# The second modulation group of the first layer, moved from the opening stage into the projection stage

## The edit

Group 1 leaves the opening and joins group 2 in the projection's ring. Its pieces 0 to 2 are multiplied in the first tile, 3 to 5 in the second and 6 and 7 in the third, each time between the tile's second sum of squares and the product with `fold`. Since its sum holds bank 7 through all three tiles, both sums of squares now use bank 6, and each waits for the root taken from the one before. TensorE's loop over the tiles becomes three written-out passes. Behind the tiles come group 1's transposes, then group 2's products; ScalarE and VectorE take group 1 in front of group 2, behind what they do for the last tile.

```diff
@@ start
-        mod = Modulation(st, g, io, 0, [0, 1], room=[room[:, i] for i in range(2)])
+        mod = Modulation(st, g, io, 0, [0], room=[room[:, i] for i in range(2)])
...
-                mod.scalar(act, 1)
...
-                for i, k0, k1 in ((1, 0, 3), (2, 3, 6)):
-                    mod.tensor(pe, 1, k0, k1)
+                for i in (1, 2):
                     for u in range(3):
                         turn_block(i, u)
-                mod.tensor(pe, 1, 6, KD)
-                mod.turn(pe, 1)
...
-                mod.vector(dve, 1)
@@ mla_project
-        mod = Modulation(st, g, io, 0, [2], room=[m.wo_whole[:, i] for i in range(2)])
+        mod = Modulation(st, g, io, 0, [1, 2], room=[m.wo_whole[:, i] for i in range(2)])
...
-                with pe.Fori(0, NT) as i:
+                for i in range(NT):
...
                         pe.wait_ge(sq, NM * i + n1)
+                        if i + j:
+                            pe.wait_ge(rt, 2 * i + j)
                         for n in range(n0, n1):
-                            last = pe.matmul(PS[:, 6 + j, 0:TILE], g.ones[:], sqr[:, n, :], start=(n == n0), stop=(n == n1 - 1))
+                            last = pe.matmul(PS[:, 6, 0:TILE], g.ones[:], sqr[:, n, :], start=(n == n0), stop=(n == n1 - 1))
...
                     sum_up(1, KQ, NM)
+                    mod.tensor(pe, 0, 3 * i, min(3 * i + 3, KD))
                     pe.wait_ge(kc_ok, i + 1)
                     pe.matmul(PS[:, NM, 0:TILE], g.fold[:], kc[:], start=True, stop=True).then_inc(fold, 1)
...
                 pe.wait_ge(rt, 2 * NT)
-                mod.tensor(pe, 0)
+                mod.turn(pe, 0)
+                mod.tensor(pe, 1)
...
-                mod.turn(pe, 0)
+                mod.turn(pe, 1)
...
-                        act.activation(root[:, j, :], PS[:, 6 + j, 0:TILE], ACT.Sqrt, scale=1.0 / width,
+                        act.activation(root[:, j, :], PS[:, 6, 0:TILE], ACT.Sqrt, scale=1.0 / width,
...
                 mod.scalar(act, 0)
+                mod.scalar(act, 1)
...
+                mod.vector(dve, 0)
                 dve.wait_ge(tp, 2)
                 dve.tensor_copy(outs[:], PS[:, 0, 0:KVR + ROPE]).then_inc(out_ok, 1)
-                mod.vector(dve, 0)
+                mod.vector(dve, 1)
```

## What the kernel has to compute

```python
def modulation(cond, w_mod, b_mod):
    m = jax.nn.silu(cond) @ w_mod + b_mod        # (2 conditions x 1024) @ (1024 x 6144)
    return jnp.split(m, N_MOD, axis=-1)          # shift1, scale1, gate1, shift2, scale2, gate2
...
sh1s, sc1s, g1s, sh2s, sc2s, g2s = modulation(c[:, None, :], w_mod[l], b_mod[l])
hs = rms_norm(xs, norm1_g[l]) * (1.0 + sc1s) + sh1s
...
def mla_project(h, w_dq, q_norm_g, w_uq, w_dkv, kv_norm_g):
    q = (rms_norm(h @ w_dq, q_norm_g) @ w_uq).reshape(b, l, MLA_HEADS, QK_NOPE + QK_ROPE)
    kv = h @ w_dkv
    ckv = rms_norm(kv[..., :KV_LORA], kv_norm_g)
...
xs = xs + g1s * os_                              # gate1 and shift2 are first used behind the attention
```

## Where the time went without the edit

| what | value |
|---|---|
| time, median of 3 runs | 3777.27 us (3777.0 to 3778.39) |
| the profiled execution's own time | 3773.32 us |
| its span | 3771.7 us |
| TensorE busy over the span | 3478.3 us, 92% |
| opening, from the start to the projection's first transfer | 66.3 us |
| 38 to 45 us: TensorE busy, granted clock | 4.91 of 7 us, 0.59 |
| 119 to 153 us (projection): TensorE busy, granted clock | 34.00 of 34 us, 1.00 |
| 186 to 206 us (its end and what follows): TensorE busy, granted clock | 11.63 of 20 us, 0.70 |

### Its profile

How to read it: one execution, slowest core, us unless ns; L and a number is a source line. 1 busy time by engine, 2 the same in 40 slices (tenths; PEclk the granted TensorE clock), 3 DMA queues, 4 the chain that set the end, 5 groups by cost and what they waited for, 6 DMA issues and landing times. The chain is left out here.

```text
span 3771.7 us, 58702 instructions
## 1 busy us (share of the span) xinstructions
PE 3478.3 (92%) x23311; PEld 2979.6 (79%) x23311; DVE 1406.6 (37%) x2339; ACT 1177.4 (31%) x1927; POOL 1107.8 (29%) x758
## 2 busy tenths in 40 slices
PE   5989999996999999996999899897998599999995
PEld 3578888873999999996999888665554599999995
DVE  2246656545111111113444355587443411111112
ACT  3134444421222222223222211564221122222222
POOL 0100000000455555542001111786000255555552
PEclk8999999997999999998999999998998799999998
DMA  8020000137888888884223466655441588888885
GB/s 316 21 66 10 11 10 7 35 118 305 290 288 290 288 290 289 290 287 135 84 82 104 145 233 227 244 182 205 151 162 73 199 290 289 289 289 289 289 289 186
DMA packets 333251, 720.96 MB, mean 191 GB/s; under 512 B 24525, under 2 KB 82338, under 8 KB 314978
## 3 DMA queue, kind: packets, MB, share of 16 engines
q1 hardware_dynamic: 306112, 641.61, 47.1%
q0 software_dynamic: 25504, 73.15, 6.6%
q10 hardware_dynamic: 1538, 4.85, 0.3%
HBM read 621.63 MB, written 97.94 MB: 191 GB/s over the span
## 5 line engine op out<-in xcount | busy, mean ns | idle before, releaser
L1662 POOL TENSOR_TENSOR moe_wd_lo<-moe_wd,moe_wd_hi 128x2048 fp32r<-128x2048 f32 x128 | 575.6, 4527 | 23.7 <-ACT moe_wd_hi L1763 22.9
L1721 PE MATMUL banks<-moe_xT,mix_wg 128*128 128x144 f32 x4096 | 522.1, 287 | 3.4 <-DVE moe_xT L1800 1.8
L1721 PEld LDWEIGHTS banks<-moe_xT,mix_wg 128*128 128x128 f32 x4096 | 514.6, 191 | 6.8 <-issue 4.1
L1721 PE MATMUL banks<-moe_xT,mix_wu 128*128 128x144 f32 x4096 | 517.5, 286 | 0.0
L1721 PEld LDWEIGHTS banks<-moe_xT,mix_wu 128*128 128x128 f32 x4096 | 508.2, 190 | 0.0
L1825 DVE TENSOR_TENSOR moe_hid_p<-moe_sg,banks 128x96 f32<-128x96 f32 (+1 forms) x96 | 23.3, 243 | 934.8 <-ACT moe_sg L1779 934.8
L1763 ACT CAST moe_wd_hi<-moe_wd 128x2048 fp32r<-128x2048 f32 x128 | 236.6, 1897 | 36.6 <-DMA moe_wd<-in_moe_w_down 36.2
L99 PE MATMUL banks<-h_hi,conv_w_hi 128*128 128x384 f32 x576 | 195.1, 339 | 11.9 <-DVE conv_w_lo L2042 11.9
L99 PE MATMUL banks<-moe_wd_hi,moe_hid_hi 128*128 128x512 f32 x512 | 205.8, 402 | 0.0
L101 PE MATMUL banks<-moe_wd_hi,moe_hid_lo 128*128 128x512 f32 x512 | 202.5, 395 | 0.0
L100 PE MATMUL banks<-moe_wd_lo,moe_hid_hi 128*128 128x512 f32 x512 | 202.5, 395 | 0.0
(11 more groups left out here) (492 smaller groups left out, 7112.9 us busy)
## 6 DMA issues: line engine op xcount, KB each, us to landing
mix_wg<-in_moe_w_gate SPq DMA_DIRECT2D x64, 2048.0 KB, 8.0
mix_wu<-in_moe_w_up SPq DMA_DIRECT2D x64, 2048.0 KB, 13.1
moe_wd<-in_moe_w_down SPq DMA_DIRECT2D x64, 2048.0 KB, 18.5
d_hin<-ssmz_h SPq DMA_DIRECT2D x18, 1024.0 KB, 6.3
ssd_hin<-d_hin SPq DMA_DIRECT2D x18, 1024.0 KB, 8.0
ssd_x<-d_xs SPq DMA_DIRECT2D x17, 1024.0 KB, 10.0
topk_m_w<-in_w_mod SPq DMA_DIRECT2D x16, 1024.0 KB, 7.9
room<-d_xs SPq DMA_DIRECT2D x16, 1024.0 KB, 5.7
```

Source lines behind the costliest of these rows:

```text
L1662: pool.tensor_tensor(wd_lo[:, half, ks], wd[:, half, ks], wd_hi[:, half, ks].bitcast(F32), ALU.subtract).then_inc(dlo_ok, 1)
L1721: last = pe.matmul(PS[:, bank, CAP * (f - a):CAP * (f - a + 1)], w[:, f // 4, k, P * (f % 4):P * (f % 4) + P], xT[:, k, :], start=(k == 0) ...
```

## Expected

Bounds: gapless TensorE in the projection; transfers, VectorE and ScalarE in the opening. The delayed refill gave +14 to +15 us, already including the products' 6.9 and the opening's 1; forecast 3791 us, range 3785 to 3796.

## On the chip

Change in run time: +0.5%.

| what | before | after |
|---|---|---|
| median of 5 runs | 3778.39 us (3777.0 to 3779.23) | 3795.9 us (3795.0 to 3797.33) |
| ratio | | 1.005, interval 1.004 to 1.0061 |
| span of the profiled execution | 3771.7 us | 3795.7 us |
| projection stage, first transfer to the next stage's first transfer | 66.27 to 199.94: 133.67 us | 67.72 to 222.38: 154.66 us |
| start of the next stage (attention) | 199.94 us | 222.38 us |

What follows compares the result with a forecast made beforehand.

Steps and rivals of the forecast that it cites:

- products in the projection are paid in full, 6.9 us: Projection stage, TensorE without a gap: eight added pieces at about 0.87 us each cost 6.9 us, all on its path.
- the opening gives 1 us back: Opening: second group's last VectorE work ends at 65.36 us, ScalarE's last transposes at 63.64; at most 1.7 us, 1 taken.
- the third group would have to wait, and start near 195: Behind the tiles: third group's products wait for the second group's row copy; first product at 195.2 us instead of 181.09.
- the refill keeps its 12.5 us and the stage's end its distance behind it: Projection's tail: four-piece ring refill, 12.5 us, runs from 197 to 209.5, some 14.8 us later; the stage's end follows.
- The way in which it would have ended not slower: Opening reads 8 MB less, input lands 5 us sooner, refill takes 9 us: 3783 us; chance within 0.2% 0.10, faster 0.03.

## Looking back

### Why the prediction was right in kind and short in size

**The main cause.** The move put the second group's end on the only path there was behind the tiles. TensorE may not multiply the third group before the second group's row is copied out of the shared bank; ScalarE takes that copy behind the last tile's casts; and the ring's last four buffers are filled only from the third group's own products on. In the trace TensorE idles 7.54 us for the copy and the third group's first product comes at 199.60 us, not 181.09; the part behind the tiles grew from 18.87 to 31.33 us, which is 12.46 of the 20.99 us that the stage grew; the other 8.53 lie in the tiles. Three kernels that each take one part away show it. With the copy alone moved in front of the casts, the kernel took 3786.13 us, 11.2 above the kernel before on the same chip. With that copy left late but the last four pieces not read, it was 5.8 above. With the second group's products left out of the tiles and the rest kept, it was 11.6 above. The changed kernel itself was 17.5 us above on the chip of the first result and 19.5 on the chip where the products were left out; on the chip of the other two it was not run.

**That products in the projection are paid in full, 6.9 us: right in kind, 1 us short.** The three tiles grew by 3.58, 2.91 and 2.04 us, 8.53 in all. Leaving the products out took 7.9 us away from that stretch of the first trace, and 8.0 us of time on one chip (3793.77 against 3785.82 us). In a second trace of the changed kernel the three tiles had grown by 7.8 us only, so some 0.7 us of the 8.53 vary from one execution to another. In the second and third tile the growth is the estimate for three and for two pieces (2.6 and 1.7 us) and 0.3 us more each time; what the 0.3 us are is not shown.

**That the opening gives 1 us back: not seen.** The step took the end of the second group's last work (65.36 us) against the end of ScalarE's transposed blocks (63.64), and allowed for a lower clock. In the trace the projection started 1.45 us later, of which 1.19 us are the input's last third, landed at 35.16 instead of 33.97. With the opening changed alone the time was 3775.12 us against 3774.96, a ratio of 1.0 (0.999 to 1.001); this interval is nearly 4 us wide to each side, so it does not exclude a gain of 1 us. What ends the opening without the second group is the transposes' own chain: ScalarE's last block ended at 66.85 us in the changed kernel against 63.64 before, 2.0 us more than the later landing explains (0.8 in the second trace). These transposes run slower when nothing is multiplied between them: the last 24 took 5.38 us with a granted clock of 0.52, and 2.84 us at 1.00 when resident pieces were multiplied once more in front of them. The Trainium skill says of this, in "TensorE: Matmul & The Clock Gate", section "What's actually happening", that the default state is throttled and activity releases it; the trace agrees, with 4.50 us for those 24 transposes in the changed kernel and 2.84 before. What that clock is worth in time is open: between the two kernels that differ in it the opening's end moved by 0.5 us against the landing, the medians of ten executions by 2.0. How the input's last third landed, from 33.97 to 35.71 us over the eight traces, moved the projection's start by as much. From that landing to the projection's start it was 32.30 us before and 31.27 to 32.56 in the seven traces without the second group in the opening, so part of the 1 us may be there and be lost in the landing. Why the only trace with the second group's reads has the earliest landing is not shown.

**That the third group would have to wait, and start near 195: right, at 199.60.** The wait was read from the casts' end, and the lag from the `fold`'s end to the first product, 8.55 us, is nearly what the forecast's figures give (8.2). The 4.4 us of difference are the opening (2.45 between the forecast and the trace), the tiles (1.6) and 0.35 of the copy and transposes behind the casts, which took 1.64 us where 1.3 were put.

**That the refill keeps its 12.5 us and the stage's end its distance behind it: the mis-sized term, and the step that failed.** The forecast took both over from the kernel before: 12.5 us from the first order of the refill to the last piece's product, and 5.2 from there to the next stage, 17.7 us together. In the changed kernel they took 14.35 us (201.60 to 215.95) and 6.43, so 20.8 us, and in its second trace 13.98 and 6.42, so 20.4. The order of events there is this. Before, TensorE came to the third group at full clock and gave the buffers back at 0.87 us each. Now it comes from 7.54 us of idle time, gives the first at 1.8 us each, and the last four orders spread over 4 us instead of 3; the last piece and the transposes behind it run at the lower clock. That the slower start is what lengthens the refill is argued, not shown. Two kernels with the projection left as it was took 12.43 and 5.20 us, and 13.54 and 6.41, their four orders all within 3 us. So up to 2.3 of the 3.1 us can also come without any pause, and taking the refill from one trace as a fixed length was the mistake.

Against the first trace, whose next stage starts 22.4 us later where 14.8 were forecast, the terms that were short are the opening (2.45 us), the refill (1.85), the tiles (1.6) and the refill's end (1.2), with 0.5 in small. Against the second trace, where it starts 20.7 us later, they are 1.8, 1.5, 0.9 and 1.2, with 0.55 in small. The forecast of 3791 us also lay a little under its own sum, since +13.7 us is less than the +14 to +15 that it had added up. The timed runs show less of the loss, 17.5 and 19.5 us against 24.0 between the two first traces, so they pass the forecast by 3.8 and 5.8 us: one traced execution lay 5 us off its kernel's median.

**The way in which it would have ended not slower** (less reading in the opening lets the input land 5 us sooner) did not come about: the last third landed between 34.2 and 35.7 us in every trace without the second group's reads, and at 33.97 with them. The refill did not shorten to 9 us in any run; the shortest was 12.4.

**Still open.** The refill and the pause were not taken away together, and a third buffer pair or a bank of its own for the second group was not tried; so how much of what the four unread pieces gave back (9.6 us of the stage) overlaps with what the earlier copy gave back (7.7 us of it) is not shown. The two cannot be added: both shorten the same chain. With the 7.9 us of the products the three parts come to more than the 21.0 us that the stage had grown.

### What to carry to other kernels

Work is hidden only where its engine idles: leaving these products, their reads and transposes out of the opening changed the time by 0.2 us, within an interval of nearly 4 us to each side, while between products of a TensorE that was busy for all of the tile they cost 7.9 us. When two accumulations share a bank, look for who frees it: a copy of 0.6 us behind its engine's last casts held back the next group's products and, through them, four transfers of 1 MB; moving that one instruction alone brought the next stage from 222.38 to 214.13 us. And do not carry a refill's length over from one trace as if it were fixed: with the same schedule it took 12.4 to 13.5 us, and behind the pause 13.8 to 14.4. The Trainium skill's page "DMA: Bandwidth & Descriptors" says under "Rules for kernel authors" to issue a transfer early and wait for it late. Here the ring could not do so, because its buffers hung on the delayed products, and four pieces not read shortened the stage by 9.6 us.

### What the runs showed of the hardware

- Two pieces of eight products took 1.92 us in a running sequence, and a single one 1.94 us behind a wait of 0.5 to 2.5 us for its transfer, in one and the same stage. 24 transposes took between 2.84 and 5.38 us; the last ones of the opening took 2.84 at a granted clock of 1.00 behind products, and 5.38 at 0.52 behind 2.9 us of idle time.
- Of four pieces of 1 MB ordered within 3 us, the last was multiplied 12.43, 12.50 and 13.54 us after the first order; with the orders spread over 4 us behind the pause it was 13.76, 13.98 and 14.35 us, and with the orders spread over 6 us, without a pause, 15.31.
- The part of the execution behind the projection, the same in all kernels of this study in its schedule, took 3567.6 to 3574.0 us from one execution to another, so that a difference of 5 us between two traces says nothing without the timed runs.
